# One fused two-model forward pass on Trainium2: the conditioning product in 1024-column units, part of it moved behind the up phase, weight sums made in place, and 18 more weight units by seven block products

**Profiler page.** One profiled execution on the slowest core, in us unless ns is written; L12 is line 12 of the kernel. 1 busy time (PEld: TensorE's weight loads), 2 busy tenths in 40 slices (PEclk: granted clock), 3 DMA queues, 4 the chain that ended last, 5 costly groups with the idle time before them and its releaser, 6 DMA issues.

```text
span 2408.9 us, 41954 instructions
## 1 busy us (share of the span) xinstructions
PE 2386.9 (99%) x17412; PEld 2184.3 (91%) x17412; DVE 1625.6 (67%) x3307; ACT 717.3 (30%) x1445; POOL 154.4 (6%) x268
## 2 busy tenths in 40 slices
PE   9999999999999999999999999999999999999998
PEld 7879999987899998999998899898899999989998
DVE  6653887566289847688744389954477984638983
ACT  3442211144312121433132233223433431544321
POOL 2000110000021000001000031011000000000000
PEclk9999999999999999999999999999999999999999
DMA  7935995474399746589454399744334555335442
GB/s 218 242 90 177 338 306 197 141 191 122 106 325 318 250 149 189 189 311 307 160 172 139 106 336 317 242 149 123 108 118 160 168 170 167 110 107 173 162 164 97
DMA packets 403272, 458.40 MB, mean 190 GB/s; under 512 B 50751, under 2 KB 374776, under 8 KB 403084
## 3 DMA queue, kind: packets, MB, share of 16 engines
q1 hardware_dynamic: 370098, 340.53, 45.1%
q0 software_dynamic: 29936, 112.73, 12.9%
q10 hardware_dynamic: 3050, 2.46, 0.4%
HBM read 451.48 MB, written 1.29 MB: 188 GB/s over the span
## 4 chain that ended last, share of the span: by engine, by line
PE 93%; DVE 4%; DMA 1%; issue 1%; ACT 0%; POOL 0%; DVEq 0%; POOLq 0%
PE job_bank L1021 37%; PE job_bank L1097 28%; PE job_bank L1076 11%; PE mix_bank L1076 4%; PE job_bank L1606 4%; PE job_bank L1105 1%; PE mix_bank L1553 1%; PE job_bank L1581 1%; PE mix_bank L1525 1%; DVE sb_arena L3047 1%; PE mix_bank L1567 1%; DVE sb_arena L3091 0%; PE mix_bank L1052 0%; PE mix_bank L1897 0%; PE job_bank L1329 0%
## 5 line engine op out<-in xcount | busy, mean ns | idle before, releaser
L1021 PE MATMUL job_bank<-sb_h,sb_ring 128*128 128x256 f32 (+1 forms) x3456 | 770.3, 380 | 0.7 <-DVE sb_h L3324 0.7
L1021 PEld LDWEIGHTS job_bank<-sb_h,sb_ring 128*128 128x128 f32 (+1 forms) x3456 | 644.9, 189 | 95.0 <-issue 9.2
L3047 DVE SCALAR_TENSOR_TENSOR sb_arena<-sb_arena,sb_c_act 128x512 f32<-128x512 f32 x336 | 252.7, 752 | 10.6
L3154 DVE SCALAR_TENSOR_TENSOR sb_arena<-sb_arena,sb_par 128x256 f32<-128x256 f32 x440 | 204.6, 506 | 9.2 <-ACT sb_arena L2179 5.3
L1076 PE MATMUL job_bank<-sb_h,sb_ring 128*128 128x128 f32 x1600 | 184.1, 275 | 1.4 <-ACT sb_h L2482 1.4
L1076 PEld LDWEIGHTS job_bank<-sb_h,sb_ring 128*128 128x128 f32 x1600 | 181.2, 192 | 1.8 <-issue 1.6
L1097 PE MATMUL job_bank<-sb_t,sb_ring 128*128 128x128 f32 x1248 | 165.5, 275 | 0.0
L2179 ACT ACTIVATE sb_arena<-sb_arena,sb_par 128x256 f32<-128x256 f32 x220 | 120.2, 593 | 119.0 <-DVE sb_arena L3122 117.8
L1097 PE MATMUL job_bank<-sb_h,sb_ring 128*128 128x128 f32 x1152 | 152.8, 276 | 0.0
L1097 PEld LDWEIGHTS job_bank<-sb_t,sb_ring 128*128 128x128 f32 x1248 | 152.2, 192 | 0.0
L1097 PE MATMUL job_bank<-sb_arena,sb_ring 128*128 128x128 f32 x1216 | 151.9, 275 | 0.0
(11 more groups left out here) (519 smaller groups left out, 3362.9 us busy)
## 6 DMA issues: line engine op xcount, KB each, us to landing
sb_arena<-in_ada_w POOLq DMA_DIRECT2D x96, 1024.0 KB, 7.5
sb_ring<-in_ffn_w_up SPq DMA_DIRECT2D x88, 1024.0 KB, 5.3
sb_ring<-in_w_up SPq DMA_DIRECT2D x44, 1024.0 KB, 6.7
sb_ring<-in_ffn_w_down SPq DMA_DIRECT2D x32, 1024.0 KB, 5.0
sb_ring<-in_w_in SPq DMA_DIRECT2D x24, 1024.0 KB, 6.1
sb_ring<-in_w_down SPq DMA_DIRECT2D x16, 1024.0 KB, 5.0
sb_ring<-in_hg_w_in SPq DMA_DIRECT2D x16, 1024.0 KB, 5.5
sb_ring<-in_ml_w_up SPq DMA_DIRECT2D x16, 1024.0 KB, 5.4
```

The source lines that it names most:

```text
L1021: mm = pe.matmul(o, st, mv, start=(k0 + k == 0 and t == 0), stop=(k0 + k == kn - 1), skip_group_check=True)
L3047: ins = vec.scalar_tensor_tensor(out=o, in0=w, scalar=col, in1=o, op0=ALU.mult, op1=ALU.add)
L3154: ins = vec.scalar_tensor_tensor(out=o, in0=fraw[:, i % 2, v, j:j + T], scalar=pcol(column, (l * FFN_TAPS + j) * width + c), in1=o, op0=AL ...
```

**Old kernel.**

| | before |
|---|---|
| median of 3 runs | 2409.67 us (2407.22 to 2412.18) |
| span of the profiled execution | 2408.9 us |
| TensorE busy | 2386.9 us, 99% |
| VectorE busy | 1625.6 us, 67% |
| ScalarE busy | 717.3 us, 30% |
| GpSimd busy | 154.4 us, 6% |
| chain that ended last | PE 93%, DVE 4%, DMA 1%, issue 1% |
| L3047, steps of the conditioning product on VectorE | x336, 252.7 us |
| granted TensorE clock | nine tenths or more in every slice |

**Task.**

```python
# D = 1024, T = 256 tokens, F = 2816
def adaln(c, w, b):                       # c (1, 1024), w (1024, 6144)
    m = jax.nn.silu(c) @ w + b
    return [t[:, None, :] for t in jnp.split(m, 6, axis=-1)]

# first stack, each of 2 layers
h = rms_norm(x, norm2_w[i])
g, u = jnp.split(h @ w_up[i], [D_FF], axis=-1)
g = depthwise_conv_centered(g, ffn_conv_w[i], ffn_conv_b[i])
x = x + (jax.nn.silu(g) * u) @ w_down[i]

# second stack, each of 4 layers
def conv_ffn(h, w_up, conv_w, conv_b, w_down):
    u = causal_dwconv(h @ w_up, conv_w, conv_b)
    gate, val = jnp.split(u, 2, axis=-1)
    return (jax.nn.silu(gate) * val) @ w_down
y = conv_ffn(h, ffn_w_up[i], ffn_conv_w[i], ffn_conv_b[i], ffn_w_down[i])
x = layer_norm(DN_ALPHA * x + (1.0 + gate2) * y, post_ln_g[i, 1], post_ln_b[i, 1])
```

**Patch.** The conditioning product takes a unit as 256 inputs by 1024 outputs, not 512 by 512: two steps of VectorE on 1024 columns in place of four on 512. The ring for its loads goes from four buffers to three. Fifteen of the 24 units are spread over the up phase; from there on, the units go alternately through two of the buffers, as the first one's place holds weight sums in the down phase. Of these nine units four are computed ahead of the join of d1 and five behind it. TensorE adds four units at a time after jobs 9, 15 and 21 of the up phase, then ahead of the first half of d3, ahead of the last unit of d2, and behind it.

The sums of the weight blocks are made in three operations, not four, the first of them in place in the ring, and a form slot holds three sums as before, the last two made by one operation. In the first stack five value units of each of the two layers go over to seven block products, and in the second stack's first two layers four more gate units each: 18 in all. ScalarE keeps the corner of such a job when the next job's middle has been kept. `red`, `std` and `rstd` are now parts of one tile, which also serves as a second place for partial outputs.

```diff
@@ -60,13 +60,14 @@
 BIG = 3.0e38
 UC = 256
 RING = 5
-ADA_RING = 4
-ADA_PARTS = 10
+ADA_RING = 3
+ADA_COLS_AT_ONCE = 4 * UC
 PAIRS = NH // 2
 ADA_COLS = 6 * D // P
 ADA_UNITS = 6 * D // UC
+ADA_BESIDE_UP = 15
 FAST_FROM = 2
-FAST_PAIRS = (2, 3, 5, 6, 8, 9)
+FAST_VALUES = (1, 3, 5, 7, 9)
 FORMS = 3
...
@@ -501,9 +501,15 @@
         fcv_at = ffn.at
         fcv = ffn(2, 4, T)
         ada_at = ffn.at
-        ada_w = ffn(ADA_RING, 4, 2 * UC)
-        ada_part = ffn(ADA_PARTS, UC)
+        spare_at = ffn.at
+        ffn(8 * UC)
+        ada_w = ffn(ADA_RING, 2, ADA_COLS_AT_ONCE)
+        ada_part = ffn(2, ADA_COLS_AT_ONCE)
         ada_rows = ffn(UC)
+
+        ada_buffer = [c % 3 if c < ADA_BESIDE_UP else 1 + (c + 1) % 2 for c in range(ADA_UNITS)] * L2
+        ada_before = [max((m for m in range(n) if ada_buffer[m] == b), default=None) for n, b in enumerate(ada_buffer)]
+        ada_landed = [16 * ada_buffer[:n + 1].count(b) for n, b in enumerate(ada_buffer)]
 
         half_k = 4
         quarter_n = half_k * P
...
@@ -646,9 +653,10 @@
         def fast_up(stack, l):
 
             gates, values, _ = glu_jobs(stack, l)
-            if stack == 2 and l >= FAST_FROM:
-                return [job for both in zip(gates[1:], values[1:]) for job in both]
-            return gates[1:] if stack == 1 else [gates[i] for i in FAST_PAIRS]
+            if stack == 2 and l < FAST_FROM:
+                return gates[1:]
+            return [job for i in range(1, FT // 2)
+                    for job in (gates[i], values[i]) if job is gates[i] or stack == 2 or i in FAST_VALUES]
 
         def fast_down(stack, l):
...
@@ -954,12 +966,13 @@
                 for c in range(ADA_UNITS):
                     if c >= 8:
                         next(beside, None)
-                    if n >= ADA_RING:
-
-                        pool.wait_ge(s.ada_acc, n - ADA_RING + 1)
-                    src = a["ada_w_2"][layer][c % 2 * D // 2:(c % 2 + 1) * D // 2, c // 2 * 2 * UC:(c // 2 + 1) * 2 * UC]\
+                    if ada_before[n] is not None:
+
+                        pool.wait_ge(s.ada_acc, ada_before[n] + 1)
+                    src = a["ada_w_2"][layer][c % 4 * 2 * P:(c % 4 + 1) * 2 * P,
+                                              c // 4 * ADA_COLS_AT_ONCE:(c // 4 + 1) * ADA_COLS_AT_ONCE]\
                         .rearrange("(k p) c -> p k c", p=P)
-                    pool.dma_start(ada_w[:, n % ADA_RING, :, :], src).then_inc(ada_in[n % ADA_RING], 16)
+                    pool.dma_start(ada_w[:, ada_buffer[n], :, :], src).then_inc(ada_in[ada_buffer[n]], 16)
                     n += 1
 
             pool.wait_ge(s.tail_x, 8)
...
@@ -1117,12 +1130,12 @@
                 pe.wait_ge(unit_in[unit % RING], landed[unit])
                 a11, _, a21, _ = corners(unit, kt)
                 yield from quarter_steps(bank[:, 3, :], a11, rows[:, 0:kt // 2, 0:P], None, True)
-                pe.wait_ge(s.form_first, 2 * f + 1)
+                pe.wait_ge(s.form_first, f + 1)
                 pe.wait_ge(s.tform_ready, n_t + 1)
-                yield from quarter_steps(bank[:, 1, :], form_slot(unit)[0], forms[:, 0, :, :])
-                pe.wait_ge(s.form_first, 2 * f + 2)
+                yield from quarter_steps(bank[:, 1, :], a21, forms[:, 0, :, :])
+                pe.wait_ge(s.form_last, f + 1)
                 pe.wait_ge(s.tform_ready, n_t + 2)
-                yield from quarter_steps(bank[:, 2, :], a21, forms[:, 2, :, :], s.mid_ready)
+                yield from quarter_steps(bank[:, 2, :], form_slot(unit)[1][:, 1, :, :], forms[:, 2, :, :], s.mid_ready)
 
             def last_steps(job, rows, forms, n_t):
 
...
@@ -1172,11 +1184,10 @@
                     pe.wait_ge(s.mid_read, fast_no[job[0]] + 1)
                 if cross:
                     cross_products(job, u, rows)
-                pe.wait_ge(s.form_last, form_no[unit] + 1)
                 pe.wait_ge(s.tform_ready, n_t + 3)
-                sums = form_slot(unit)
-                quarter(bank[:, 3, :], sums[1][:, 0:kt // 2, :], forms[:, 1, :, :])
-                quarter(bank[:, 1, :], sums[2][:, 0:kt // 2, :], rows[:, kt // 2:kt, P:T])
+                s2, both = form_slot(unit)
+                quarter(bank[:, 3, :], s2[:, 0:kt // 2, :], forms[:, 1, :, :])
+                quarter(bank[:, 1, :], both[:, 0, 0:kt // 2, :], rows[:, kt // 2:kt, P:T])
                 quarter(bank[:, 2, :], a22, forms[:, 3, :, :]).then_inc(s.unit_used, 1)
 
             def x_sums(half):
...
@@ -1366,8 +1377,7 @@
                 kind = "square" if stack == 1 else "mean"
 
                 def condition(n):
-                    if n in (9, 17):
-                        ada_quad()
+                    if n in (9, 15, 21):
                         ada_quad()
 
                 fast_ups(stack, l, before, ns, kind, condition)
@@ -1401,11 +1411,13 @@
                 first_products(d2, 1, *over_f(1))
                 first_products(d2, 2, *over_f(2))
                 ada_quad()
-                ada_quad()
                 tail = half_steps(d3, row_of, 0)
                 fill(tail, 2 * KD)
-                for u in range(3):
+                for u in range(2):
                     last_products(d2, u, *over_f(u))
+                ada_quad()
+                last_products(d2, 2, *over_f(2))
+                ada_quad()
                 for mm in tail:
                     pass
                 mm.then_inc(s.half_done, 1)
...
@@ -3025,31 +3047,35 @@
 
             ada_n = [0]
 
-            def ada_half():
-
-                u = ada_n[0]
-                vec.wait_ge(ada_in[u % ADA_RING], 16 * (u // ADA_RING + 1))
-                first = u - u % 2
-                if u % 2 == 0 and u + 1 >= ADA_PARTS:
-
-                    vec.wait_ge(s.ada_summed, (u + 1 - ADA_PARTS) // 4 + 1)
-                o = ada_part[:, first % ADA_PARTS:first % ADA_PARTS + 2, :].rearrange("p u c -> p (u c)")
-                for k in range(4):
-                    w = ada_w[:, u % ADA_RING, k, :]
-                    col = c_act[:, u % 2 * 4 + k:u % 2 * 4 + k + 1]
-                    if u % 2 == 0 and k == 0:
+            def ada_unit():
+
+                n = ada_n[0]
+                vec.wait_ge(ada_in[ada_buffer[n]], ada_landed[n])
+                if n % 4 == 0 and n >= 8:
+
+                    vec.wait_ge(s.ada_summed, n // 4 - 1)
+                o = ada_part[:, n // 4 % 2, :]
+                for k in range(2):
+                    w = ada_w[:, ada_buffer[n], k, :]
+                    col = c_act[:, n % 4 * 2 + k:n % 4 * 2 + k + 1]
+                    if n % 4 == 0 and k == 0:
                         ins = vec.tensor_scalar(o, w, col, None, ALU.mult)
                     else:
                         if k:
                             settle()
                         else:
-                            own(s.ada_acc, u)
+                            own(s.ada_acc, n)
                         ins = vec.scalar_tensor_tensor(out=o, in0=w, scalar=col, in1=o, op0=ALU.mult, op1=ALU.add)
-                    if k < 3:
+                    if k == 0:
                         step(ins)
                     else:
                         ins.then_inc(s.ada_acc, 1)
                 ada_n[0] += 1
+
+            def ada_units(count):
+
+                for _ in range(count):
+                    ada_unit()
 
             def ada_copy():
 
@@ -3084,16 +3110,18 @@
 
             def weight_forms(unit, kt):
 
-                a11, a12, a21, a22 = corners(unit, kt)
-                f = [v[:, 0:kt // 2, :] for v in form_slot(unit)]
+                a11, _, a21, a22 = corners(unit, kt)
+                n = kt // 2
+                right = slot(unit)[:, n:kt, :].rearrange("p k (g c) -> p g k c", c=P)
+                s2, both = form_slot(unit)
                 vec.wait_ge(unit_in[unit % RING], landed[unit])
+                vec.tensor_tensor(a21, a21, a22, ALU.add).then_inc(s.form_first, 1)
+                own(s.form_first, form_no[unit] + 1)
                 form_free(vec, unit)
-                vec.tensor_tensor(f[0], a21, a22, ALU.add).then_inc(s.form_first, 1)
-                own(s.form_first, 2 * form_no[unit] + 1)
-                vec.tensor_tensor(a21, a11, a21, ALU.subtract).then_inc(s.form_first, 1)
-                step(vec.tensor_tensor(f[1], f[0], a11, ALU.subtract))
-                settle()
-                vec.tensor_tensor(f[2], a12, f[1], ALU.subtract).then_inc(s.form_last, 1)
+                step(vec.tensor_tensor(s2[:, 0:n, :], a21, a11, ALU.subtract))
+                settle()
+                vec.tensor_tensor(both[:, :, 0:n, :], right, s2[:, 0:n, :].unsqueeze(1).to_broadcast([P, 2, n, P]),
+                                  ALU.subtract).then_inc(s.form_last, 1)
 
             def row_forms(rows, forms):
 
@@ -3189,21 +3217,42 @@
                 row_forms(h[:, :, :], hform)
                 if stack == 2:
                     due(s.h_ready, 2 * KD)
```

(152 more changed lines are left out.)

3 lines of the change are left out of this document (removed).

**Forecast.** TensorE, busy 99% of the span, was taken as the bound: 2409.7 - 12 (block products) + 44 (waits for conditioning sums) = 2441.7 us. It predicted 2441 us, range 2412 to 2462.

**After the run.** Run time went up by 2.5%.

The changed kernel takes 2469.76 us (2468.82 to 2471.66, 4 runs), the kernel before 2409.2 us (2407.22 to 2412.18, 4 runs). The ratio is 1.0249, 95% interval 1.0235 to 1.0264: 60 us slower, where 31 us slower was forecast.

A forecast was written before the change was run, and what follows sets the result against it.

The forecast's parts named there:

- That the wait decides: Down phase, four blocks: TensorE waits for the last conditioning sum, about 11 us in each, 44 us in all.
- the two loads on that path: Down phase, VectorE's units 21 and 23: each load 0.75 us of issue and 6 of landing, so unit 23 ends near 1222.5.
- That a wait costs its own length: TensorE in four blocks: the waits entered the sum as 44 us, with no further term for work behind them.
- That 18 units by seven block products save 12 us: TensorE, 18 weight units from eight block products to seven: 0.66 us a unit, 12 us less.

**Why the direction was right and the size was not.**

**Main cause.** The change leaves 9 of each block's 24 conditioning units to the down phase, where the kernel before had 2. There they pass through two buffers, and TensorE's last sum of them stands ahead of the rest of the first half of the last job, d3. TensorE waited for that sum 60.6 us in four waits of about 15 us, and worked at half clock behind each, which cost another 8 us. With 20 of 24 units beside the up phase, and the sums moved to suit, the waits were gone and the kernel took 2404.8 us, against 2469.8 with the change and 2409.5 before.

**That the wait decides: right.** The prediction named it, the sum that it is for, and the four blocks in which it falls. It sized it at 11 us a block, 44 us in all; the trace has 60.6. This is the first term that was mis-sized. A small part is arithmetic: unit 23 at 1222.5 us and TensorE at 1210.7 us are 11.8 us apart, 47 us in four blocks. In the second stack's first block VectorE ended unit 19 at 1229.2, 34.7 us after TensorE began d1 at 1194.5, where the estimate had 32.4: VectorE had stood still for 4.9 us for a load of weights of the down phase, where it waited 1.5 us in the kernel before. From there to the end of unit 23 it took 20.7 us, not 18.7. The estimate gave each of the two loads on that path 6 us to land behind its issue. Unit 21's data were there 6.0 us after the start of the issue, but the load of unit 22, issued 2 us behind it, took 9.4 us and that of unit 23 took 9.0, with DMA moving 335 to 387 GB/s from 1230 to 1245 us and the next stage's weights being fetched as well. The Trainium skill, page "DMA: Bandwidth & Descriptors", section "Bandwidth", gives 6.15 us of DMA time for one transfer of 1 MB; the 6.0 us of unit 21, 0.7 us of issue included, are near it. All three loads had others beside them, that of unit 21 from 2 us behind its issue on, and 9.4 and 9.0 us are what the last two took so. Without the loads of units 21 to 23 the waits fell to 17.1 us in all and the kernel took 2427.2 us.

**That a wait costs its own length: wrong, and this step was missing.** The sum of the forecast held nothing for TensorE's clock. In the second stack's first block the granted clock stood at 1.00 when TensorE ran dry at 1234.7 us, was at 0.50, which is 1.2 of 2.4 GHz, from about 1237.5, and came back to 1.00 about 4.5 us after work was taken up at 1250.0. The 56 records behind the sum, the rest of the first half of d3, took 8.18 us, not 6.42. From the start of the last conditioning sum to the end of those 56 records the four blocks took 36.0 us in all, against 27.7 with 20 units beside the up phase, where these four waits and the drops behind them are absent: the low clock cost 8.3 us, 1.6 to 3.0 a block. TensorE's busy time as a whole was 7.4 us longer (2386.7 against 2379.3 us). The Trainium skill, page "TensorE: Matmul & The Clock Gate", section "Part 1: The HAM clock gate (the "warmup" mystery)", says that the idle state is the slow one, at 1.2 GHz, and that activity releases it; the trace agrees, with 0.50 in the wait and 1.00 again after renewed work.

**That 18 units by seven block products save 12 us: nearly right.** The forecast took 0.66 us a unit (its seven products of 0.89 us are 6.23 us, not 6.26, which changes little). A unit saved 0.65 us in the two blocks where it was read from stage to stage without waits. In the changed kernel, with waits and low clock taken off, the four blocks are 10.6 us shorter than with plain units and 20 conditioning units beside the up phase. With 20 units there, giving the 18 units back to plain products cost only 7.0 us. The second block lost 3.6 us, 2.8 of them in waits for weight sums, and a fall of the clock elsewhere, worth 1.6 us, was absent in the profile with plain units. The changed kernel itself, with 15 units there, has no waits for weight sums in that block.

**The conditioning sums on TensorE: a term that the forecast left out.** Six single ones a block in place of three pairs cost about 1.0 us a block: a single one takes 0.57 us and a pair 1.00, and the group behind either takes 0.2 us more. In the run with 20 units beside the up phase and plain units the four blocks are 3.4 us longer than in the kernel before.

**The sum.** In the profiled executions TensorE's idle time rose by 58.6 us: 60.6 of the new waits, less 2.0 of others. Its busy time changed by -0.2 us: 7.4 for the low clock, 3.5 in what is left without the block products (the single sums), and -11.1 for the block products, with the 1.6 us of the absent fall of the clock put back. That is 58.4 us, the growth of the span. The forecast's range ended at 2462 us. It was passed because the wait was taken 4 us too short in each block and the low clock was left out; by itself the wait would have given about 2461.5 us, the measured time less 8.3, which is just inside it. Of the 17.1 us of waits that stay without the loads of units 21 to 23, the share of VectorE's steps and that of what it waited for before them were not tried apart.

**What to carry to other kernels.**

A sum that an in-order engine takes up late must be timed by the last buffer that feeds it: with two buffers, each pair of units costs a release, a load and the work, here about 10 us for 5.2 us of work (20.7 us for four units). When work is moved out of a busy phase, compare it with the time left until its result is wanted, and put no wait ahead of work that doesn't need it: moving the same sum behind half of the last job took 20 us off. Price a wait of the matmul engine with the slower work that follows it, not only with its length.

**What the runs showed of the hardware that was not expected.**

The clock fell even behind short waits. In the run without the loads of units 21 to 23 TensorE waited 2.65 us in the first block and 2.35 us in the second, and the 56 records behind took 8.15 us in both, in place of 6.42; behind the wait of 4.93 us they took 8.30. Timeline of the first block in that run, then its windows (busy time of PE, PEld, DVE, ACT and POOL, granted clock, DMA share, GB/s):

```profile
434.30 0.64 PE L1070 MATMUL mix_bank<-sb_arena,sb_unit_sel 128*32 128x256 f32 x8 [2.65 <-DVE sb_arena L3073]
434.86 8.15 PE L1094 MATMUL job_bank<-sb_arena,sb_ring 128*128 128x128 f32 x56
```

```profile
431.65:434.30 2.65, 0.01 (x1) 0.01 (x1) 2.62 (x3) 0.38 (x1) 0.00 (x0) 1.00 1.01 282
435.00:436.00 1.00, 1.00 (x8) 1.00 (x9) 0.97 (x3) 0.00 (x1) 0.00 (x0) 0.80 1.09 385
436.00:437.00 1.00, 1.00 (x7) 1.00 (x6) 0.64 (x2) 0.62 (x1) 0.00 (x0) 0.50 0.57 191
439.00:440.00 1.00, 1.00 (x11) 1.00 (x10) 0.00 (x0) 0.00 (x0) 0.00 (x0) 0.99 0.00 0
```

The clock was still 1.00 through this wait. It fell only when TensorE had worked again for more than 1 us, and it was back at 439. So a look at the clock within a wait doesn't show what the wait costs.

In the changed kernel, after waits of 14.5 to 16.0 us, the 56 records took 9.04, 7.65, 8.18 and 7.74 us in the four blocks. The loss behind a wait, sum and 56 records together, was 1.6 to 3.0 us there and 1.6 to 2.8 us behind the waits of 2.35 to 7.17 us in the run without those loads.

Nor does the same wait always have the same effect. In a later stage of the second stack TensorE waits 2.0 to 2.1 us for VectorE in each of the six kernels. The clock fell behind it in four of the profiles, those of the kernel before and of the changed one among them, and stayed at 1.00 in two. Right behind this wait, with 20 units beside the up phase (first line) and the same with plain units (second line):

```profile
2092.00:2096.00 4.00, 4.00 (x19) 3.76 (x19) 1.87 (x3) 1.22 (x3) 0.00 (x0) 0.57 0.00 0
```

```profile
2100.00:2102.00 2.00, 2.00 (x15) 1.90 (x16) 0.73 (x1) 1.23 (x2) 0.00 (x0) 1.00 0.00 0
```

The stage took 136.3 us in the first and 134.7 in the second. What decides between the two is not shown.

And two steps of VectorE on 1024 columns took 2.60 us where four on 512 took about 3.1. This gave no time by itself: with 20 units beside the up phase and plain units VectorE was busy 1576.2 us, not 1625.6, and the kernel took 2.3 us more than before.
